# Decay applied to the recurrent state by GpSimd ahead of the state's matmuls, VectorE's bf16 state in halves, and plan priorities of their own for each pair of layers

## The diff under test

Before, a link's `vh` was: VectorE `Hsum = Hp + px`, VectorE `Hb = Hsum * decay` in bf16, and GpSimd `Hp = Hsum * decay` in fp32. After, GpSimd makes `HE = Hp * decay` in a step `he` that is planned ahead of the link's `cx`; VectorE then makes `Hb = px * decay + HE` as two instructions of 64 columns, each with its own event, and `Hp = px * decay + HE` as two more behind them (step `vp`). TensorE waits for the halves of `Hb` one at a time. The ranks of the plan and the order of the token blocks can now differ between layers 0/1 and 2/3, and every rank has a new value (the order is as before); the modelled cost of a table switch of ScalarE goes from 1.49 to 1.39.

```diff
-"vh": "V.59|D.35 G.57",
+"he": "G.57", "vh": "V.46", "vp": "V.46",
-ORDER = ((0, 1, 4, 2, 3), (4, 0, 1, 2, 3))
-RANKS = dict(chains=3.54, schains=4.21, sepis=4.57, epis=3.61, batches=2.41, lora=3.77, joins=2.92, k=2.25, decays=5.7, r=3.74,
-             v=4.99, mixlock=3.44, mixearly=3.46, mixlate=6.7, mixper=1.25, out=4.09, adds=1.01, norms=0.42, odd=0.52, d1=1.13,
-             mixC=2.49, gates=4.04, oddout=4.94, oddadds=1.37, oddnorms=1.71, first=2.87)
+ORDER = (((0, 1, 4, 2, 3), (4, 0, 1, 2, 3)), ((0, 1, 4, 2, 3), (4, 0, 1, 2, 3)))
+RANKS = dict(chains=(2.14, 2.2), schains=(4.08, 0.77), sepis=(4.57, 2.86), epis=(4.12, 4.64), batches=(0.85, 0.82), lora=(4.17, 2.84),
+             joins=(1.56, 2.83), k=(0.65, 0.24), decays=(4.46, 5.35), r=(4.29, 5.81), v=(5.03, 5.71), mixlock=(4.86, 3.64),
+             mixearly=(2.92, 0.97), mixlate=(4.52, 5.9), mixper=(0.75, 1.25), out=(5.19, 4.38), adds=(1.47, 0.13), norms=(1.39, 0),
+             odd=(0, 5.49), d1=(1.42, 1.18), mixC=(4.31, 1.29), gates=(5.99, 3.52), oddout=(5.39, 5.51), oddadds=(3, 3.36),
+             oddnorms=(2.28, 4.57), first=3.51)
-SWITCH = 1.49
+SWITCH = 1.39
...
+        P.step("he", P.since, **kw)
         yield P.step("cx", P.since, **kw)
...
-        yield P.step("vh", P.since, **kw)
+        st = P.step("vh", P.since, **kw)
+        P.step("vp", P.since, **kw)
+        yield st
...
+def ranks(L):
+    return {k: v[L // 2] if isinstance(v, tuple) else v for k, v in RANKS.items()}
...
             if k_ == "cx":
-                pe.wait_ge(..., ("Hb",) + key)
+                pe.wait_ge(...)
                 for q in range(2):
+                    pe.wait_ge(("Hb",) + key + (q,))
...
-            dve.wait_ge(("pH",) + key, ("Hp", L, pg, gc - 1) if gc else ("Hp", L, 0, 31) if pg else ("evenset", L))
-            tt(out=M.Hsum, in0=M.Hp[:, 2 * pg:2 * pg + 2, :], in1=M.ps["px"][:, 256:384].rearrange("p (q e) -> p q e", q=2),
-               op=ALU.add).then_inc(*B.on("dve_c", ("Hsum",) + key, over(s["px"])))
-            dve.wait_ge(("Hsum",) + key, ("eend",) + it["id"] + (0,), ("eend",) + it["id"] + (1,), ("Yc", L, pg, gc - 1) if gc else None)
-            tt(out=M.Hb[(gc + 1) % 2], in0=M.Hsum, in1=en, op=ALU.mult).then_inc(*B.on("dve_c", ("Hb", L, pg, gc + 1)))
+            if k_ == "vh":
+                dve.wait_ge(("pH",) + key, ("HE",) + key, ("eend",) + it["id"] + (0,), ("eend",) + it["id"] + (1,),
+                            ("Yc", L, pg, gc - 1) if gc else None)
+            for q in range(2):
+                ins = stt(out=M.Hb[(gc + 1) % 2][:, q, :] if k_ == "vh" else M.Hp[:, 2 * pg + q, :],
+                          in0=M.ps["px"][:, 256 + q * 64:320 + q * 64], scalar=M.eend[it["buf"]][:, q, cg:cg + 1], in1=M.HE[:, q, :],
+                          op0=ALU.mult, op1=ALU.add)
+                if k_ == "vh":
+                    ins.then_inc(*B.on("dve_c", ("Hb", L, pg, gc + 1, q)))
+            if k_ == "vp":
+                ins.then_inc(*B.on("dve_c", ("Hp",) + key, over(s["px"])))
...
-            pool.wait_ge(("Hsum",) + key)
-            tt(out=M.Hp[:, 2 * pg:2 * pg + 2, :], in0=M.Hsum, in1=en, op=ALU.mult).then_inc(*B.on("pool_c", ("Hp",) + key))
+            pool.wait_ge(("eend",) + it["id"] + (0,), ("eend",) + it["id"] + (1,),
+                         ("Hp", L, pg, gc - 1) if gc else ("Hp", L, 0, 31) if pg else ("evenset", L))
+            tt(out=M.HE, in0=M.Hp[:, 2 * pg:2 * pg + 2, :], in1=en, op=ALU.mult).then_inc(*B.on("pool_c", ("HE", L, pg, gc)))
```

More of the change, by code:

```diff
@@ L200, in __init__ @@
         self.Hb = [sb("Hb%d" % i, [128, 2, 64], BF16) for i in range(2)]
-        self.Hsum = sb("Hsum", [128, 2, 64])
+        self.HE = sb("HE", [128, 2, 64])
         self.X = sb("X", [128, 128], BF16)
@@ L369 @@
 TAKES = {"nsq": ("A", "b"), "nmm": ("P", "ps"), "k2": ("A", "b0"), "j1": ("V", "b1"), "lora": ("AV", "qs"), "k1": ("AV", "qs"), "r1": ("AV", "qs"),
-         "v1": ("AV", "qs"), "cx": ("P", "px"), "cy": ("P", "py"), "vh": ("V", "Hp"), "a1": ("A", "g0"),
+         "v1": ("AV", "qs"), "cx": ("P", "px"), "cy": ("P", "py"), "he": ("G", "Hp"), "vh": ("V", "HE"), "a1": ("A", "g0"),
          "a2": ("V", "g2"), "a3": ("A", "g1"), "e0": ("A", "g0"), "e1": ("A", "g1"), "e2": ("A", "g2")}
 FREES = {"nmm": ("P", "b"), "ks": ("P", "b0"), "jb": ("P", "b1"), "lora": ("V", "qs"), "kx": ("V", "qs"), "rx": ("V", "qs"), "vx_": ("V", "qs"),
-         "vh": ("VG", "px Hp"), "e0": ("A", "py"), "nfin": ("V", "ps"), "a4": ("V", "g0 g1 g2"), "e5": ("V", "g0 g1 g2")}
+         "he": ("G", "HE"), "vp": ("V", "px Hp"), "e0": ("A", "py"), "nfin": ("V", "ps"), "a4": ("V", "g0 g1 g2"), "e5": ("V", "g0 g1 g2")}
 class Plan:
@@ L1067, in even_streams @@
     for pg in range(2):
-        order = ORDER[pg]
+        order = ORDER[L // 2][pg]
         for tb in order:
@@ L1075, in even_streams @@
             it["eends"] = ([("HS",) + it["id"] + (q,) for q in range(2)] if smp else
-                           [("Hb", L, pg, tb * 8 + 8), ("Hp", L, pg, tb * 8 + 7)])
+                           [("Hp", L, pg, tb * 8 + 7)])
             items.append(it)
-    R = RANKS
+    R = ranks(L)
     return [Stream(R["chains"], gen_chains(P, L, items)), Stream(R["epis"], gen_epis(P, L, items, 0)),
@@ L1380, in pe_program @@
             if k_ == "cx":
-                pe.wait_ge(prior(s["px"]), ("KR", 0) + o, ("KR", 1) + o, ("tok", 0) + o, ("tok", 1) + o, ("Hb",) + key)
+                pe.wait_ge(prior(s["px"]), ("KR", 0) + o, ("KR", 1) + o, ("tok", 0) + o, ("tok", 1) + o)
                 for q in range(2):
                     u = q * 4 + c
+                    pe.wait_ge(("Hb",) + key + (q,))
                     for hp in HP:
@@ L1978, in dve_program @@
             L, pg = it["L"], it["pg"]
-            dve.wait_ge(("evenset", L), ("Yc", L, 0, 31) if pg else None, ("Hb", L, 0, 32) if pg else None)
-            e.memset(M.Hb[0], 0.0).then_inc(*B.on("dve_c", ("Hb", L, pg, 0)))
-        elif k_ == "vh":
+            dve.wait_ge(("evenset", L), ("Yc", L, 0, 31) if pg else None, ("Hb", L, 0, 32, 1) if pg else None)
+            e.memset(M.Hb[0], 0.0).then_inc(*B.on("dve_c", ("Hb", L, pg, 0, 0), ("Hb", L, pg, 0, 1)))
+        elif k_ in ("vh", "vp"):
             w, cg = s["w"], s["cg"]
@@ L1986, in dve_program @@
             key = (L, pg, gc)
-            en = M.eend[it["buf"]][:, :, cg:cg + 1].to_broadcast([128, 2, 64])
-            dve.wait_ge(("pH",) + key, ("Hp", L, pg, gc - 1) if gc else ("Hp", L, 0, 31) if pg else ("evenset", L))
-            tt(out=M.Hsum, in0=M.Hp[:, 2 * pg:2 * pg + 2, :], in1=M.ps["px"][:, 256:384].rearrange("p (q e) -> p q e", q=2),
-               op=ALU.add).then_inc(*B.on("dve_c", ("Hsum",) + key, over(s["px"])))
-            dve.wait_ge(("Hsum",) + key, ("eend",) + it["id"] + (0,), ("eend",) + it["id"] + (1,), ("Yc", L, pg, gc - 1) if gc else None)
-            tt(out=M.Hb[(gc + 1) % 2], in0=M.Hsum, in1=en, op=ALU.mult).then_inc(*B.on("dve_c", ("Hb", L, pg, gc + 1)))
+            if k_ == "vh":
[9 more added lines that the diff above has]
+                ins.then_inc(*B.on("dve_c", ("Hp",) + key, over(s["px"])))
         elif k_ == "sx5":
@@ L2271, in pool_program @@
                op=ALU.add).then_inc(*B.on("pool_w", ("T", 1) + w["own"]))
-        elif k_ == "vh":
+        elif k_ == "he":
             w, cg = s["w"], s["cg"]
@@ L2275, in pool_program @@
             L, pg = it["L"], it["pg"]
-            key = (L, pg, it["tb"] * 8 + cg)
+            gc = it["tb"] * 8 + cg
             en = M.eend[it["buf"]][:, :, cg:cg + 1].to_broadcast([128, 2, 64])
-            pool.wait_ge(("Hsum",) + key)
-            tt(out=M.Hp[:, 2 * pg:2 * pg + 2, :], in0=M.Hsum, in1=en, op=ALU.mult).then_inc(*B.on("pool_c", ("Hp",) + key))
+            pool.wait_ge(("eend",) + it["id"] + (0,), ("eend",) + it["id"] + (1,),
+                         ("Hp", L, pg, gc - 1) if gc else ("Hp", L, 0, 31) if pg else ("evenset", L))
+            tt(out=M.HE, in0=M.Hp[:, 2 * pg:2 * pg + 2, :], in1=en, op=ALU.mult).then_inc(*B.on("pool_c", ("HE", L, pg, gc)))
         elif k_ == "sx5":
```

## The program it belongs to

```python
for layer in range(DEPTH):                     # DEPTH = 4
    h = rmsnorm(x, norm_w[layer])
    if layer % 2 == 0:                         # gated convolution || RWKV-7, 8 heads x 64
        ...
        def step(S, inp):                      # wkv7_scan, over the tokens, S is 64 x 64 per head
            r_t, w_t, k_t, v_t, kk_t, a_t = inp
            sa = jnp.einsum('bhij,bhj->bhi', S, -kk_t)
            S = (S * w_t[:, :, None, :] + sa[..., None] * (kk_t * a_t)[:, :, None, :]
                 + v_t[..., None] * k_t[:, :, None, :])
            return S, jnp.einsum('bhij,bhj->bhi', S, r_t)
        ...
    else:                                      # causal pooling || chunked spatial gating
        ...
    x = x + out                                # out = concat(branches) @ w_out
y = rmsnorm(x, final_norm_w)
```

## The kernel as it stood

| | before |
|---|---|
| median of 3 runs | 2033.84 us (2033.2 to 2081.67) |
| profiled execution, own time / span of its slowest core | 2049.65 us / 2048.6 us |
| spans of the 8 cores | 2014.3 to 2048.6 us |
| mean granted TensorE clock, by core | 0.948 to 0.965 |
| PE busy | 1748.6 us (85%), 22500 matmuls |
| VectorE busy | 1336.6 us (65%), 2685 instructions |
| ScalarE busy | 1217.5 us (59%), 2475 instructions |
| GpSimd busy | 399.0 us (19%), 634 instructions |
| chain that ended last, by engine | PE 58%; ACT 13%; DVE 12%; issue 12%; DMA 3% |
| ScalarE table loads (L1556) | 207, 265.6 us |
| filler matmuls (L1276) | 1706, 130.8 us |
| GpSimd's `Hp<-Hsum,eend` (L2279), 128x128 fp32 | 128, mean 500 ns, 63.9 us |

### One profiled run, no edit

How to read it: one execution, slowest core, us unless ns; L and a number is a source line. 1 busy time by engine, 2 the same in 40 slices (tenths; PEclk the granted TensorE clock), 3 DMA queues, 4 the chain that set the end, 5 groups by cost and what they waited for, 6 DMA issues and landing times.

```text
span 2048.6 us, 62748 instructions; the slowest of 8 cores (2014.3 to 2048.6 us)
## 1 busy us (share of the span) xinstructions
PE 1748.6 (85%) x22500; PEld 1043.3 (51%) x22727; DVE 1336.6 (65%) x2685; ACT 1217.5 (59%) x2475; POOL 399.0 (19%) x634
## 2 busy tenths in 40 slices
PE   4799887888888889799988788888878898978987
PEld 1455655655655644444444555565555564443444
DVE  1666676676777456677667667757667635766666
ACT  2656776776765546572456766676776554755223
POOL 0022253242332000000003323314223300000000
PEclk8888899999999999999999999999999999999999
DMA  8220001100101473521561000210001335352117
GB/s 201 63 43 2 18 23 38 24 7 30 19 11 40 108 188 116 145 52 24 157 181 22 19 7 23 54 23 12 24 8 23 71 116 153 109 147 49 24 46 226
DMA packets 66736, 135.63 MB, mean 66 GB/s; under 512 B 9728, under 2 KB 21376, under 8 KB 62848
## 3 DMA queue, kind: packets, MB, share of 16 engines
q1 hardware_dynamic: 60384, 94.47, 14.4%
q0 software_dynamic: 6048, 37.15, 10.3%
HBM read 126.69 MB, written 42.04 MB: 82 GB/s over the span
## 4 chain that ended last, share of the span: by engine, by line
PE 58%; ACT 13%; DVE 12%; issue 12%; DMA 3%; SPq 1%; POOL 1%; DVEq 0%; ACTq 0%; POOLq 0%
PE p L1254 37%; DVE hT L1857 3%; ACT L1556 3%; PE py L1276 3%; PE p L1513 2%; PE p L1347 2%; ACT work L1579 2%; PE p L1358 2%; PE p L1485 1%; PE p L1332 1%; PE p L1367 1%; PE p L1309 1%; DMA ws<-w_odd 1%; PE px L1393 1%; DMA work<-xT 1%
## 5 line engine op out<-in xcount | busy, mean ns | idle before, releaser
L1254 PE MATMUL p<-hT,ws 128*128 128x512 bf16 (+2 forms) x4035 | 789.9, 347 | 89.3 <-DVE hT L1857 19.7
L1254 PEld LDWEIGHTS p<-hT,ws 128*128 128x128 bf16 x4176 | 373.3, 101 | 420.5 <-issue 149.4
L1556 ACT ACT_TABLE_LOAD x207 | 265.6, 1283 | 4.7 <-PEq L2404 1.1
L1590 ACT ACTIVATE work<-work 128x512 bf16<-128x512 f32 (+1 forms) x200 | 105.9, 560 | 130.5 <-DVE work L1866 40.9
L1866 DVE TENSOR_TENSOR work<-work,p 128x512 f32<-128x512 f32 (+1 forms) x160 | 94.0, 604 | 93.9 <-PE p L1254 89.6
L1572 ACT ACTIVATE work<-p,prm 128x512 f32<-128x512 f32 (+1 forms) x130 | 81.6, 628 | 121.8 <-PE p L1254 74.1
L1665 ACT CAST work<-p 128x512 bf16<-128x512 f32 (+1 forms) x168 | 96.4, 576 | 91.6 <-PE p L1347 88.3
L2279 POOL TENSOR_TENSOR Hp<-Hsum,eend 128x128 f32<-128x128 f32 x128 | 63.9, 500 | 442.9 <-DVE Hsum L1989 442.8
L1254 PE MATMUL p<-yTa,ws 128*128 128x512 bf16 (+1 forms) x624 | 142.2, 348 | 5.5 <-DVE work L1866 3.4
L1254 PE MATMUL p<-yTb,ws 128*128 128x512 bf16 (+1 forms) x627 | 142.8, 349 | 0.5
L1276 PE MATMUL py<-cb 128*128 128x128 bf16 x1706 | 130.8, 227 | 0.9 <-issue 0.6
(11 more groups left out here) (207 smaller groups left out, 3480.8 us busy)
## 6 DMA issues: line engine op xcount, KB each, us to landing
xd<-work SPq DMA_DIRECT2D x96, 256.0 KB, 2.4
work<-xd SPq DMA_DIRECT2D x96, 256.0 KB, 5.6
work<-xT SPq DMA_DIRECT2D x64, 256.0 KB, 7.2
ws<-w_even POOLq DMA_DIRECT2D x14, 1024.0 KB, 9.6
ws<-w_odd POOLq DMA_DIRECT2D x14, 1024.0 KB, 8.7
yT<-work SPq DMA_DIRECT2D x32, 256.0 KB, 2.3
ws<-w_even POOLq DMA_DIRECT2D x8, 768.0 KB, 8.1
Hs<-swkv SPq DMA_DIRECT2D x8, 512.0 KB, 4.2
```

Source lines behind the costliest of these rows:

```text
L1254: ins = mm(M.ps[ps[0]][:, cols], lhsT=M.WS[slot[0]][:, w0 + k * 128:w0 + (k + 1) * 128], rhs=src(k, sl), start=k == 0, stop=k == 7)
L1556: e.add_instruction(mybir.InstLoadActFuncSet(name=M.nc.get_next_instruction_name(), engine=mybir.EngineType.Activation, act_func_set_id=fu ...
L1590: A(out=M.b[k % 2][:, 0:n], in_=M.xb[tb % 2][:, k, 0:n], func=AF.Square).then_inc(*B.on("act_norm", ("sq",) + s["b"]))
```

## Timing with the edit

New time over old: 1.0089, so slower.

The changed kernel is slower. The ratio of its runs to those of before is 1.0089, with a 95% interval of 1.0059 to 1.0118, which is 18 us of 2034 (12 to 24). Its runs took 2051.55 to 2181.66 us; in the longer ones one die had a lower clock, and the ratio goes by the others.

A forecast was written before the change was run, and what follows sets the result against it. TensorE was taken to bound the kernel, but not wholly, with some 30 us in 200 of an even layer lost to many small waits. 2034 - 7 (state sooner) + 8 (VectorE's work) - 15 (order) = 2020 us, range 1990 to 2048.

The forecast's parts named there:

- A better order might win 5% of the idle time, 15 us.: Whole plan: new ranks act on roughly 15% idle TensorE, about 300 us over the span; winning 5% gives 15 us.
- The state's first half sooner by 300 ns, at most 7 us won.: State chain: first bf16 half some 300 ns sooner; TensorE waited 7.1 us for that state, so at most 7 us won.
- a forecast sum of +1: Link arithmetic alone: 7 us won on the state, 8 us charged for VectorE's new waits; comes out near zero.
- VectorE: 55 to 80 us more.: Links on VectorE: four instructions, 1.0 to 1.2 us in place of 0.58; 55 to 80 us more, costing 5 to 10.
- the estimate of 250 to 300: VectorE's 64-column instruction from PSUM: 250 to 300 ns, estimated from 346 ns for 128 columns of the same operation.
- The other side.: VectorE's extra 70 us delay evictions, output products pile up at layers' ends: 2055 us; slower by over 2% has chance 0.05.

## Afterwards

### Why the prediction was wrong

Main cause: the priorities of their own for layers 2 and 3. With the priorities of layers 0 and 1 used for them, and all else as in the change, the kernel takes 0.9967 of the time before in place of 1.0089, 25 us less (18 us by the median core of the profiled executions). Sharing them in layer 2 alone gave 1.0026, in layer 3 alone 1.0018, so both layers take part; the exact split is not sharp. The forecast was 2020 us, faster than the 2034 of before; measured was 1.0089 of before, or 2052 us.

- **"A better order might win 5% of the idle time, 15 us."** This is the step that failed: the term for the new order, put at 15 us faster, came out at some 13 us slower (18 us in all, less the 5 that the new arithmetic cost in the old order). A size was guessed for an effect of unknown sign. With the priorities of layers 0 and 1 in all layers the new order would be worth 12 us (7 us faster than before, with the 5 of the arithmetic added back), near the guess, though nothing in the prediction's reasoning gave that size; both figures are estimates that add the effects up. The own priorities turned it round: against the set of layers 0 and 1 in the same places they lost in both layers (764 against 755 us in layer 2, 225 against 215 in layer 3). They are not all that changed in layer 2, which before took 738 us: 17 us of its loss stay with the shared priorities too, and layer 0 (834 to 823) and layer 3 (231 to 215) more than make up for them. What makes those 17 us is open.
- **What a poor order looks like.** In the first of layer 2's two passes over the prompt, TensorE idles 48 us in place of 33, in small waits, no line of them over 6.3 us in sum; its waits for ScalarE there grew from 15 to 25 us. It is granted its lower level, 1.2 of 2.4 GHz, more often: 20 us of full-speed time lost in place of 9. On one core (core 1), in the 10 us ahead of six of the nine stretches at the lower level TensorE had been idle for a quarter to a half of the time, against 15% in the pass as a whole; and this plan put 370 fillers there, not 429. By the Trainium skill, "TensorE: Matmul & The Clock Gate", Part 1, an idle array is given the lower rate and a busy one the full; the trace agrees in the main, since the four measured kernels with these priorities in layer 2 (45 to 48 us idle) lost 20 to 21 us of clock in this pass and the four without (33 to 42 us idle) 6 to 9. Among the latter the idle sum does not order the loss: 33 us idle lost 9, 40 us idle lost 6. Which of the own ranks does it was not tried.
- **The state's first half sooner by 300 ns, at most 7 us won.** The state was sooner (0.28 us after VectorE's start for the first half and 0.48 for the second, in place of 0.68 for the whole), but where the chain waits nothing could be won. The bank of the product was freed by the *first* of two VectorE instructions before (0.29 us) and by the *last* of four after (0.86 us), and the next link's first product writes that bank. The diff says so: the bank's release moved from the sum to the end of `vp`. The prediction did not follow it. TensorE's wait at the head of a link rose from 7.1 to 18.1 us (6.4 to 18.9 by the median core). The Trainium skill, "PSUM — Partial Sum Buffer", section on bank collisions, says to guard PSUM by bank and quadrant and not by address, so the release cannot simply be dropped although the columns differ; no run here shows a collision.
- **Price of that.** The new arithmetic in the old order costs 5 us (1.0024, 1.0008 to 1.0041), against a forecast sum of +1 (7 us won at the head of the links, 8 lost to VectorE's extra work). In the new order, the bank freed after the second instruction (the new chunk's product left out of the fp32 state) gave 10 us back (1.0041), all in layer 2. The old arithmetic in full, which frees the bank sooner but has the state 0.2 us later, gave none that can be told from noise (1.0075 against 1.0089). So the held bank carries up to 10 of the 18 us with these priorities, and it is not shown how far this overlaps with what the priorities cost. It is not the main cause: with the priorities of layers 0 and 1 everywhere the kernel still waited 15.2 us for the bank and was faster than before.
- **VectorE: 55 to 80 us more.** It was 29 for the whole engine; a link's instructions alone went from 75 to 110 us. The 64-column instruction has a duration of 277 ns, inside the estimate of 250 to 300, but back to back the next starts 0.2 us behind the first, so four take 0.86 us in place of 1.0 to 1.2. The Trainium skill, "VectorE: DVE Perf Modes", cycle table in the section on the TRN2 errata, gives 120 + 64 cycles from PSUM, an estimate of 192 ns; the trace agrees with it for the distance of starts, not for the duration of one.
- **The other side.** The forecast named a way to 2055 us, close to what was measured, but the way did not show. It had VectorE's extra work land ahead of evictions that TensorE waits for: TensorE's waits for VectorE other than at the head of a link were 106 us before and after (medians over the cores). And it had output products pile up behind the chains: the end of layer 2 behind its last link took 84 us against 94. What grew, beside the wait at the head, was TensorE's wait for ScalarE, from 96 to 112 us; it was 108 to 114 in the four kernels with the own priorities in layer 2 and 91 to 96 in the four without. TensorE's largest wait by sum, for the normed input of its projections, rose from 25 to 30 us, but was 29 with the priorities of layers 0 and 1 everywhere too, so it is not the loss.

### What to carry to other kernels

A new order is not a gain until it is measured, and its sign cannot be read from how much idle time there is. Where two stages do the same work under different priorities, comparing them says where to look, but not how much: here it put 26 us on layer 2, of which its priorities carried 9 to 12, and it missed layer 3. The measure is the same stage under the other's priorities. When a consumer is to start on half of a result, list every event that it waits for, the release of the buffer it writes among them, and see which instruction carries each.

### What the runs showed of the hardware

- VectorE from PSUM: one fp32 operation with a scalar per partition takes 277 ns at 64 columns and 344 to 346 at 128, so most of it does not depend on the columns (an estimate from these two: some 208 of the 277 ns). Two of them back to back take 0.47 to 0.48 us.
- GpSimd's 128x128 fp32 product took 477 to 516 ns on average wherever it was placed. Off the chain it cost next to nothing: 2.3 us of waits in all are put down to `HE` in the changed kernel.
- ScalarE's table loads fell from 207 to 187, 26 us of its busy time, in a kernel that got slower. They have the same 3% of the chain that ended last before and after, so the loads that went had brought no time that shows there.
